# Norms as two chains over token halves, modulations in two parts, rotary partners by transfers

## What was changed

- Norms: the 512 tokens go as two halves with sums, root, reciprocal and spread each of their own; the input's tokens first. Sums and spreads of 512 tokens become matmuls of 64 columns in place of 128, twice as many.
- h_hi is written straight from the modulation on ScalarE, the unrounded value after it; the first matmuls take the two passes that need h_hi alone ahead of the pass with h_lo.
- A modulation chunk's eight matmuls go in two parts of four, placed between the steps of the chain; what remains goes among the first pieces of the next part.
- The other half of the rotary dims of two branches (16 tiles of 128x512 in all) is fetched by four SBUF-to-SBUF transfers a tile on the weights' queue; the sign goes into the table of sines, and the TensorE products for them fall away. The products for the index heads stay.

```diff
+def first_passes(N):
+    order = FIRST_SHORT if N == SEQ else FIRST
+    head = order[0:4]
+    return [(k, i, 0) for k, i in head] + [(k, i, 1) for k, i in head] + [(k, i, part) for k, i in order[4:] for part in range(2)]
+CHAIN = {"b2.0.n1": (1, 0, 2, 0, 3), "b1.1": (1, 0, 1, 0, 2), "b2.1.n2": (1, 0, 1, 0, 2), "b2.0.nm": (1, 1, 1, 1, 0), "b2.1.nm": (1, 1, 1, 1, 0)}
...
+                if c in ROTARY_AT:
+                    l, m = ROTARY_AT[c]
+                    copied_label, _, view = rotary_tile(l, m)
+                    if E.new(copied_label):
+                        sp.wait_ge(*E.at(copied_label))
...
+                    for b in (0, 8, HD, HD + 8):
+                        other = b + 8 if b % HD == 0 else b - 8
+                        sp.dma_start(partner[b:b + 8, m % 2, :], view[other:other + 8, :]).then_inc(s_partner[m % 2], 16)
...
+            def half_sums(acc, k, h, start=True, stop=True, at=0):
+                per = SEQ // GROUPS
+                for j in range(GROUPS):
+                    off = SEQ * h + per * j
+                    mm = nc.tensor.matmul(acc[GW * j:GW * j + GW, at:at + per], C("ones"), squares[:, k % 4, off:off + per],
+                                          start=(k == 0 and start), stop=(k == KD - 1 and stop))
+                return mm
...
+            def spread_half(label, bank, roots, h, at):
+                acc = take(label, fixed=bank)
+                per = SEQ // GROUPS
+                for j in range(GROUPS):
+                    row = C("ident")[:, GW * j:GW * j + 1].broadcast_to([P, P])
+                    mm = product(acc[:, SEQ * h + per * j:SEQ * h + per * j + per], row, rs[:, at:at + per], 0, 1)
...
             def norm(nm, summed_before=0):
...
+                norm_mods(chain[0])
+                for h in range(halves):
+                    last_sums(nm, h)
+                    norm_mods(chain[1 + h] if halves == 2 else chain[2])
+                for h in range(halves):
+                    if E.new(f"{nm}.root.{h}"):
+                        pe.wait_ge(*E.at(f"{nm}.root.{h}"))
+                    spread_half(f"{nm}.rs.{h}", banks[h], rs, h, SEQ // GROUPS * h)
+                    norm_mods(chain[3 + h] if halves == 2 else chain[4])
...
+                    for k, i, part in first_passes(N):
+                        if part == 0 and k == 0 and i == 2:
+                            late_mods(4)
+                        if part == 0 and k == 2 and i == 0:
+                            late_mods(6)
...
+                        if part == 0:
+                            if E.new(f"{nn}.hi{k}"):
+                                pe.wait_ge(*E.at(f"{nn}.hi{k}"))
+                            nc.tensor.matmul(acc, wh[:, k, :], x_hi[k], start=(k == 0), stop=False)
+                            nc.tensor.matmul(acc, wl[:, k, :], x_hi[k], start=False, stop=False)
+                            continue
...
-                                rotate_bank(br, i)
...
+                        A(h_hi[:, k, half_of(g)], squares[:, k % 4, half_of(g)], ACT.Identity, scale=mscale[:, k, g:g + 1],
+                          bias=mods[:, l, 24 * which + k, g:g + 1]).then_inc(shifted, 1)
...
+                def rope_tile(m):
+                    _, lab, view = rotary_tile(l, m)
+                    dve.wait_ge(s_partner[m % 2], 64 * (4 * l + m // 2 + 1))
+                    V.tensor_tensor(partner[:, m % 2, :], partner[:, m % 2, :], C("sin_part"), ALU.mult).then_inc(roped, 1)
```

More of the change, by code:

```diff
@@ L374, in program @@
         s_shift = [ctx.enter_context(nc.semaphore(f"shifted_copies_landed{n}")) for n in range(2)]
+        s_partner = [ctx.enter_context(nc.semaphore(f"partners_landed{i}")) for i in range(2)]
         s_out = ctx.enter_context(nc.semaphore("output_written"))
@@ L691, in branch_chunks, with rotary_tile @@
             return [c for br in range(3) for part in "qkvg" for c in chunks_of[f"b1.{l}.{part}{br}"]] + chunks_of[f"b1.{l}.merge"]
+        def rotary_tile(l, m):
+            part, br, j = "qk"[m % 4 // 2], m // 4, m % 2
+            buf = (qT, kT)[m % 4 // 2][br]
+            return f"b1.{l}.{part}{br}{j}.0'", f"b1.{l}.r{part}{br}{j}", flat(buf[:, 2 * j:2 * j + 2, :])
+        ROTARY_AT = {branch_chunks(l)[8 * (m // 4) + m % 4 + 4]: (l, m) for l in range(2) for m in range(8)}
         def piece_ahead(nm, i):
@@ L842, in first_features @@
                 accs, chunks = {}, {}
-                for k, i in FIRST_SHORT if N == SEQ else FIRST:
-                    if k == 0:
+                for k, i, part in first_passes(N):
[3 more added lines that the diff above has]
+                        late_mods(6)
+                    if k == 0 and part == 0:
                         if i % 2 == 0:
@@ L856, in first_features @@
                     last = k == KD - 1
[L857 to L860, removed]
+                    if part == 0:
+                        nc.tensor.matmul(out, mixer_hi(q)[:, k, :], r_hi, start=(k == 0 and i % per == 0), stop=False)
+                        nc.tensor.matmul(out, mixer_lo(c)[:, k, P * (i % 2):P * (i % 2) + P], r_hi, start=False, stop=False)
+                        continue
+                    mm = nc.tensor.matmul(out, mixer_hi(q)[:, k, :], r_lo, start=False, stop=(last and i % per == per - 1))
                     if last:
@@ L966, in normed @@
                 return [(h_hi[:, k, 0:N], h_lo[:, k, 0:N], f"{nm}.h{k}") for k in range(KD)]
+            def half_sums(acc, k, h, start=True, stop=True, at=0):
[5 more added lines that the diff above has]
+                return mm
             def norm_sums(nm, some):
+                halves = NORM_N[nm] // SEQ
                 if some[0] == 0:
-                    state["sum"] = take(f"{nm}.sum")
-                acc = state["sum"]
-                per = NORM_N[nm] // GROUPS
+                    state["sum"] = [take(f"{nm}.sum.{h}") for h in range(halves)]
                 for k in some:
@@ L976, in norm_sums, with last_sums @@
                         pe.wait_ge(*E.at(f"{nm}.sq{k}"))
-                    for j in range(GROUPS):
-                        mm = product(acc[GW * j:GW * j + GW, 0:per], C("ones"),
-                                     squares[:, k % 4, per * j:per * j + per], k, KD)
+                    for h in range(halves):
+                        mm = half_sums(state["sum"][h], k, h)
                     mm.then_inc(summed, 1)
                     E.step(summed, f"{nm}.c{k}")
+            def last_sums(nm, h):
+                if E.new(f"{nm}.sq{KD - 1}.{h}"):
+                    pe.wait_ge(*E.at(f"{nm}.sq{KD - 1}.{h}"))
+                half_sums(state["sum"][h], KD - 1, h).then_inc(summed, 1)
+                E.step(summed, f"{nm}.c{KD - 1}.{h}")
@@ new lines, in norm_banks @@
+            def norm_banks(nm, sums):
+                after = nm.replace(".n", ".ffn")
+                if after in FFNS:
+                    first = [(piece_number(after, 0) + i) % BANKS for i in (0, 1, 2, 3, 7)]
+                else:
+                    rotating = 7 if nm in ("b2.0.nm", "b2.1.nm") else state["rotating"]
+                    first = [state["bank"] % rotating]
+                    while len(first) < PARTS * NORM_N[nm] // BANK:
+                        first.append((first[-1] + 1) % rotating)
+                free = [b for b in range(BANKS) if b not in first and b not in sums] + [b for b in sums if b not in first]
+                return free[0:3]
@@ L986, in norm @@
-                early, middle = EARLY_MODS.get(nm, (0, 0))
+                halves = NORM_N[nm] // SEQ
+                chain = CHAIN.get(nm, (1, 1, 1, 1, 1))
                 norm_sums(nm, range(summed_before, KD - 1))
                 hold(nm)
[L989 to L1002, removed]
+                state["rows_bank"], *banks = norm_banks(nm, [book.banks[f"{nm}.sum.{h}"] for h in range(halves)])
@@ L1004, in hold @@
             def hold(nm):
+                state["todo"] = [(m, a) for m in MODS.get(nm, []) for a in range(2)]
                 if nm == "b1.1":
@@ L1012, in hold, with norm_mods, late_mods @@
                     state["held"] = [state["c"] + SECOND_AT.get(nm, len(MODS[nm]))]
[L1014 to L1023, removed]
+            def norm_mods(n):
+                for (l, m), a in state["todo"][0:n]:
+                    modulation(l, m, bank=state["rows_bank"], some=(a,))
+                    if a and state["c"] in state["held"]:
                         state["c"] += len(state["held"])
+                del state["todo"][0:n]
+            def late_mods(at):
+                n = len(state["todo"])
+                norm_mods(n - 2 if at == 4 and n > 2 else n)
             def context_sums(k):
@@ L1047, in joint_sums @@
                         pe.wait_ge(*E.at(f"joint.sq{k}"))
[L1048 to L1053, removed]
@@ L1064, in joint_norm @@
+                norm_mods(chain[0])
                 joint_sums(range(KD - 1, KD))
-                norm_mods(nm, early, middle)
```

(138 more changed lines are left out.)

178 lines of the change are left out of this document (87 added, 91 removed).

## What the kernel has to compute

```python
def rms_norm_2(x, g):
    y = xf * lax.rsqrt(jnp.mean(xf * xf, axis=-1, keepdims=True) + EPS)
    return (y * g.astype(jnp.float32)).astype(x.dtype)
def modulate(h, shift, scale):
    return h * (1.0 + scale) + shift
mod_l = adaln(c[:, None, :], prm)           # silu(cond) @ mod_w + mod_b, 9 vectors of 1024 per layer
mod_c = adaln(c_ctx[None, None, :], prm)
def half_ffn(x, m, name):
    sh, sc, g = m
    h = modulate(rms_norm_2(x, prm[name + "_norm"]), sh, sc)
    return x + 0.5 * g * swiglu(h, prm[name + "_w_in"], prm[name + "_w_out"])
def rope_partial(t, pos):                    # first 16 dims of a head
    rot = jnp.concatenate([t1 * cos - t2 * sin, t2 * cos + t1 * sin], axis=-1).astype(t.dtype)
```

## Baseline

| what | value |
|---|---|
| time, median of 3 runs | 2556.89 us |
| the profiled execution, time / span | 2558.64 us / 2556.6 us |
| mean granted TensorE clock | 0.992 |
| PE busy | 2482.7 us (97%), 16524 matmul records |
| DVE busy | 1308.6 us (51%) |
| ACT busy | 985.7 us (39%) |
| DMA | 356.49 MB, mean 139 GB/s, 39.5% of 16 engines on the main queue |
| chain that ended last | PE 91%, DVE 3%, DMA 2%, ACT 2%, issue 1% |

### Its profile

One profiled execution on the slowest core, in us unless ns is written; L12 is line 12 of the kernel. 1 busy time (PEld: TensorE's weight loads), 2 busy tenths in 40 slices (PEclk: granted clock), 3 DMA queues, 4 the chain that ended last, 5 costly groups with the idle time before them and its releaser, 6 DMA issues.

```text
span 2556.6 us, 39956 instructions
## 1 busy us (share of the span) xinstructions
PE 2482.7 (97%) x16524; PEld 2088.3 (82%) x16524; DVE 1308.6 (51%) x1978; ACT 985.7 (39%) x1482; POOL 45.2 (2%) x71
## 2 busy tenths in 40 slices
PE   8999999999999999999989999999999999989999
PEld 7998899998978888876457888887888887857999
DVE  5478775488753433345663443333433333355654
ACT  5346544366452222252373421224321224355432
POOL 0000000000000000000030000000000000011000
PEclk9999999999999999999999999999999999999999
DMA  6447545454442322334723222234232232633553
GB/s 246 164 149 249 181 165 198 141 182 161 150 167 85 123 83 80 109 116 154 277 102 132 99 92 101 90 112 149 94 112 88 84 122 87 199 141 107 190 191 107
DMA packets 65393, 356.49 MB, mean 139 GB/s; under 512 B 14928, under 2 KB 20176, under 8 KB 29008
## 3 DMA queue, kind: packets, MB, share of 16 engines
q1 hardware_dynamic: 65232, 354.20, 39.5%
HBM read 350.80 MB, written 1.05 MB: 138 GB/s over the span
## 4 chain that ended last, share of the span: by engine, by line
PE 91%; DVE 3%; DMA 2%; ACT 2%; issue 1%; SPq 0%; POOL 0%; DVEq 0%; ACTq 0%; POOLq 0%
PE psum L1269 16%; PE psum L1270 16%; PE psum L1271 16%; PE psum L794 11%; PE psum L831 7%; PE psum L833 6%; PE psum L832 6%; PE psum L906 1%; PE psum L912 1%; PE psum L907 1%; PE psum L1158 1%; DMA wring<-in_w_mod 1%; PE psum L937 1%; PE psum L939 1%; PE psum L938 1%
## 5 line engine op out<-in xcount | busy, mean ns | idle before, releaser
L1269 PE MATMUL psum<-h_hi,w_hi 128*128 128x512 f32 (+1 forms) x1408 | 513.5, 365 | 7.3 <-DVE h_lo L2216 5.9
L1271 PE MATMUL psum<-h_hi,w_lo 128*128 128x512 f32 (+1 forms) x1408 | 511.8, 363 | 0.0
L1270 PE MATMUL psum<-h_lo,w_hi 128*128 128x512 f32 (+1 forms) x1408 | 511.7, 363 | 0.0
L1834 ACT ACTIVATE w_hi<-wring 128x1024 fp32r<-128x1024 f32 (+1 forms) x240 | 273.2, 1143 | 525.8 <-PE psum L1271 518.5
L2392 DVE TENSOR_TENSOR w_lo<-wring,w_hi 128x1024 fp32r<-128x1024 f32 (+1 forms) x240 | 318.6, 1330 | 304.7 <-ACT w_hi L1834 304.3
L831 PE MATMUL psum<-h_hi,w_hi 128*128 128x256 f32 (+1 forms) x1176 | 357.4, 304 | 1.7 <-DVE ring_lo L2247 0.9
L833 PE MATMUL psum<-h_hi,ring_lo 128*128 128x256 f32 (+1 forms) x1176 | 348.7, 297 | 0.0
L832 PE MATMUL psum<-h_lo,w_hi 128*128 128x256 f32 (+1 forms) x1176 | 348.1, 296 | 0.0
L2247 DVE TENSOR_TENSOR ring_lo<-wring,w_hi 128x1024 fp32r<-128x1024 f32 x208 | 246.7, 1222 | 162.9 <-ACT w_hi L1712 161.0
L1269 PEld LDWEIGHTS psum<-h_hi,w_hi 128*128 128x128 f32 x1408 | 266.9, 190 | 52.5 <-issue 7.2
L1271 PEld LDWEIGHTS psum<-h_hi,w_lo 128*128 128x128 f32 x1408 | 266.8, 190 | 41.5
(11 more groups left out here) (202 smaller groups left out, 3319.3 us busy)
## 6 DMA issues: line engine op xcount, KB each, us to landing
wring<-in_w_b_ffn_in SPq DMA_DIRECT2D x80, 1024.0 KB, 4.9
wring<-in_w_mod SPq DMA_DIRECT2D x72, 1024.0 KB, 5.1
wring<-in_w_b_ffn_out SPq DMA_DIRECT2D x64, 704.0 KB, 4.0
wring<-in_w_b_merge SPq DMA_DIRECT2D x24, 1024.0 KB, 4.9
wring<-in_w_b_out SPq DMA_DIRECT2D x16, 1024.0 KB, 5.0
wring<-in_w_b_in SPq DMA_DIRECT2D x16, 1024.0 KB, 6.5
wring<-in_w_b_q SPq DMA_DIRECT2D x12, 1024.0 KB, 4.9
wring<-in_w_b_k SPq DMA_DIRECT2D x12, 1024.0 KB, 4.8
```

What stands on the lines that cost most here:

```text
L1269: nc.tensor.matmul(acc, wh[:, k, :], rhs_hi[k], start=(k == 0), stop=False)
L1270: nc.tensor.matmul(acc, wh[:, k, :], rhs_lo[k], start=False, stop=False)
L1271: return nc.tensor.matmul(acc, wl[:, k, :], rhs_hi[k], start=False, stop=(k == n - 1))
L1834: A(part_piece(w_hi, q, i), raw_piece(c, i), ACT.Copy).then_inc(weights_rounded, 1)
```

## On the chip

The edit hardly moved the run time (+0.34%).

The changed kernel takes 2565.68 us (median of 8 runs, 2562.67 to 2567.19) beside 2556.72 us for the kernel before on the same chip: 1.0034 of it, 95% interval 1.0024 to 1.0044. It is slower, by about 9 us, a third of a per cent. The profiled execution took 2564.2 us, its span 2562.4 us, at a mean granted clock of 0.990.

The account below looks back on a forecast made before the run. TensorE was taken to bound the kernel, busy 97% of the span. 17 us of removed rotary products, less 14 us of added matmuls, plus 19 us of waits gained made 22 us: 2535 us, range 2521 to 2549.

Parts of the forecast that it names:

- give transfers more time: Modulations in halves and among the first pieces leave transfers more time; part of the 19 us waits gain, no size of its own.
- the size of the gain on waits: TensorE's waits for h_lo, the reciprocal and the modulation chunks, together 26.6 us: 19 us of them taken as gained.
- Rotary: On TensorE, 16 of 22 rotary products of 128x512 go, 1.06 us each: about 17 us less; called the surest part.
- The added matmuls: On TensorE, more sum and spread records in the norms: 6 us for sums, at most 8 us for spreads, 14 us added.
- The price of a sum of 64 columns: Busy time of a norm's sum record on TensorE: 32 ns at 64 columns, against 45 ns at 128.
- at most 8 us: Upper limit for the added spreads: about 44 more records of 64 columns, each 0.18 us.
- the two held projection chunks: Rival: they leave modulations two of four slots, their wait doubles (12 us more), time ends near 2562 us; slower given 0.04.

## Review

### Why the prediction was wrong

**The main cause.** The change was forecast to take 22 us off and added 9. What it gained it lost in the order of one queue: SP's, which brings every weight chunk through the ring of four slots, and among them the 32 small transfers of the last mixer's bias table. Two places in that order cost 0.89%, some 23 us. (A mixer is the middle part of a layer of the second pair; a projection chunk is 1 MB of its weights.) The change had moved the bias transfers one chunk back: with these alone put back, the changed kernel took 2554.08 us, 0.9994 of the kernel before, where it had taken 1.0034, so their place cost 0.40%. And the change held two projection chunks in the ring ahead of each mixer: with these besides loaded one modulation chunk later, so that they no longer keep the slot that the next projection chunk needs, it took 2541.03 us, 0.9945, so that cost 0.49%. The rotary part alone, put into the kernel before, took 2542.47 us and gives 0.59%. The norms, with both places mended, add or take off nothing that these runs resolve (0.9945 against 0.9941 for rotary alone, intervals 0.9929 to 0.9962 and 0.9921 to 0.9961). -0.59 + 0.40 + 0.49 + 0.04 = +0.34%, the measured 1.0034; this sum closes by the way it is made, since each term is the difference of two measured ratios, and the two places were mended in this order only.

**The step that failed.** The prediction let the modulations in halves "give transfers more time" and put the order of the queue into its sum at nothing, without a reason. The runs showed 0.89% in its place, the larger part of the 31 us between forecast and measurement. The second step that failed is the size of the gain on waits: 19 us forecast, 8.0 us measured (below).

**Rotary.** Predicted 17 us from 1.06 us for each of 16 products, measured 0.59%, 15 us (13.7 by the medians, 2556.1 to 2542.5). In the trace with rotary alone these products fell from 23.4 to 7.8 us of busy time, 15.6 us, and the span by 15.3. Right in mechanism, and nearly in size. The transfers and the VectorE work cost nothing that shows.

**The added matmuls.** Predicted 14 us (6 of sums, 8 of spreads). In the trace of the changed kernel the sums cost 32.5 us against 33.9 before, and the spreads 16.3 against 10.8, so 4 us in all. (In the trace with both queue places mended the spreads took 18.1 us, so 6 us in all.) The price of a sum of 64 columns was read from 192 records at 32 ns each; in the changed kernel, 896 records take 21.2 us, 24 ns each. Why the 192 were dearer is not shown. A spread of 128 columns took 0.145 us in the kernel before (5.8 us by 40) and one of 64 columns 0.146 in the changed one (16.3 by 112), so half the columns saved nothing there. The "at most 8 us" priced only the 44 additional records at 0.18 us; all 112 at that price come to 20.2 us, 9.4 above the 10.8 of before, so 8 was no upper bound by its own price.

**The waits.** The prediction counted waits of 26.6 us, for the modulation chunks, the reciprocal and h_lo (the input of the products goes in two parts, the rounded h_hi and the rest h_lo), and took 19 of them as gained: the chain was to lose its h_lo step ahead of the first matmul and to have its root, spread and product halved, and the modulations in halves were to give their transfers more time. Between the trace with rotary alone and the one with both queue places mended, the waits for the modulation chunks, the reciprocal, h_lo and now h_hi fall from 11.9 + 5.9 + 10.8 = 28.6 to 5.1 + 7.1 + 2.3 + 6.1 = 20.6 us, so 8.0 us, and TensorE has 4.7 us more to do (2467.0 to 2471.7). Of the 8.0 us the modulation chunks in halves give 6.8. The new chain gives 1.2: its wait for h_lo turned for the most part into one for h_hi, which still stands behind the spread and the modulation, and the wait for the reciprocal grew by 1.2 us though the reciprocal goes in halves.

**What the prediction did not have.** It named the two held projection chunks as the danger, but looked for the loss at the modulations, whose wait was to double and fell from 12.4 to 5.1 us. The 2562 us that it gave for this case lie near the measured 2565.68 by luck: they were added up from that doubled wait and from 14 us of added matmuls, and neither came. The loss came at the next projection chunk: with the order mod, mod, held, held, mod, mod, next (mod a modulation chunk) in a ring of four, "next" gets the slot of the first held chunk, and its load is issued only when that is multiplied out. In the changed kernel TensorE waited 3.9 us for the split of this chunk in one mixer and 4.2 in the other, and with a modulation chunk in that slot both waits shrank to 0.2. And the prediction took the transfers of the bias table, which the diff does not show, as fixed in place, though they hang on a count of chunks in the plan, and the plan had been changed. VectorE, which needs the whole table before it goes on to split the next weight chunk, came late, TensorE waited 10.3 us for that split, and moving these transfers in the same way in the kernel before, with nothing else changed, gave 2567.64 us, 0.47% slower (interval 0.30 to 0.64).

**The queue.** In the changed kernel SP spends 22.8 us on issuing the 32 bias transfers, 0.62 us for most of them, while the last one lands 2.23 us after its issue; every weight behind them waits for their issue, and they themselves wait for the slot that the weight ahead of them needs. The Trainium skill's page "Perfetto Trace Analysis", section "DMA Instruction — HWDGE (DVE, Sync)", says that the time shown for such an instruction is the issuing sequencer's, from the end of its semaphore wait through the generation of descriptors, and holds no data movement; the trace agrees, with 0.62 us on the queue and 2.23 us to landing.

**The clock's share.** In the 10.3 us wait of the changed kernel and behind it (view of windows: stretch, its us, then busy us and instructions of PE, PEld, DVE, ACT, POOL, then the granted clock and the DMA's share and GB/s):

```profile
2200.20:2210.50 10.30, 0.00 (x0) 0.03 (x1) 4.77 (x10) 2.26 (x4) 0.00 (x0) 0.66 0.72 248
2210.50:2213.80 3.30, 3.30 (x15) 3.30 (x16) 3.13 (x7) 0.42 (x1) 0.00 (x0) 0.50 0.76 320
2213.80:2220.00 6.20, 6.20 (x56) 5.87 (x55) 3.53 (x5) 1.23 (x2) 0.00 (x0) 1.00 0.18 32
```

The granted clock falls while TensorE stands (0.66 in the mean over the wait), and the first 3.3 us of work after it run at 0.50, that is 1.2 GHz, before it is back at 1.00, 2.4 GHz. That is about 1.6 us on top of the wait, an estimate worked out as half of 3.3. With the bias transfers put back, TensorE still waits from 2155.2 to 2159.4 us in the last mixer, and the 2.6 us behind that wait run at 0.50 as well. The Trainium skill's page "TensorE: Matmul & The Clock Gate", section "HAM oscillation — how this bites in real kernels", describes waits for DMA between groups of matmuls that leave the next group at the lower rate; these windows agree.

**What stays open.** The waits that the slot order caused sum to 8.0 us in the trace with the bias transfers put back, while mending it took 0.49% off, 12.5 us. The two traces differ by 11.7 us of span, of which 8.0 are TensorE's waiting (73.4 against 65.4 us) and 3.7 its busy time (2475.4 against 2471.7), with the same 16888 records in both. A share of the 3.7 us is the lower clock behind the waits (mean granted clock 0.992 against 0.993); how much was not taken apart. The slot order was mended in the changed kernel and not also spoiled in the kernel before. Whether the norms alone save a few microseconds (the spans of the two profiled executions, rotary alone and both places mended, differ by 4.2 us, the medians by 1.4) was not resolved.

### What to carry to other kernels

Where one queue feeds a ring of a few slots, a change of the plan's order is a change of every slot and of every transfer that hangs on a position in the plan: list, for each chunk, whose slot it takes and what is issued ahead of it, also for transfers that the diff does not touch, before counting gains. A chunk that is held early blocks the load that comes one ring length later. Mark the same instruction in two traces, stage by stage: a loss of 17 us in one stage was hidden here under a lead of 12 us from others.

### What the runs showed of the hardware that was not expected

A transfer of 64 KB in small packets (under 512 B) keeps the issuing queue for 0.62 us, a weight chunk of 1 MB for 0.33 us. So the 32 small ones hold up a weight load by some 23 us, although the DMA engines then move only about 100 GB/s. A matmul record of 64 columns in one of four column groups costs TensorE 24 ns of busy time in the changed kernel (21.2 us by 896), against 45 ns at 128 columns in the kernel before, so that halving the columns and doubling the count was nearly free (32.5 us against 33.9). The spreads, each with a stationary operand of its own, cost the same at 64 columns as at 128, 0.146 us a record (16.3 us by 112) against 0.145 (5.8 by 40), so that doubling their count was not free. Why the two kinds differ was not tested.
